# Delta rule in chunks of 128 tokens: the inverse's off-diagonal block added to u and w by halves

**Profiler page.** How to read it: one execution, slowest core, us unless ns; L and a number is a source line. 1 busy time by engine, 2 the same in 40 slices (tenths; PEclk the granted TensorE clock), 3 DMA queues, 4 the chain that set the end, 5 groups by cost and what they waited for, 6 DMA issues and landing times.

```text
span 2254.2 us, 36793 instructions
## 1 busy us (share of the span) xinstructions
PE 2240.9 (99%) x13428; PEld 1909.7 (85%) x13428; DVE 1617.6 (72%) x2420; ACT 1118.4 (50%) x1590; POOL 37.8 (2%) x55
## 2 busy tenths in 40 slices
PE   9999999999999999999999999999999999999998
PEld 8888878888888888888888888788888888888887
DVE  6877765877777778554578777668777877775555
ACT  6566554544444444444465665555444444444443
POOL 0000010000000000000000000100000000000000
PEclk9999999999999999999999999999999999999999
DMA  8544346555555556555544434456555555555553
GB/s 252 172 135 142 112 152 203 187 186 186 186 186 186 186 186 207 196 201 197 193 150 150 151 121 140 151 168 199 190 190 190 190 190 190 188 205 186 189 196 137
DMA packets 295944, 401.29 MB, mean 178 GB/s; under 512 B 9384, under 2 KB 269634, under 8 KB 284098
## 3 DMA queue, kind: packets, MB, share of 16 engines
q1 hardware_dynamic: 295572, 400.22, 53.8%
q10 hardware_dynamic: 302, 0.13, 0.0%
HBM read 398.24 MB, written 2.10 MB: 178 GB/s over the span
## 4 chain that ended last, share of the span: by engine, by line
PE 92%; DVE 4%; DVEq 1%; ACT 1%; issue 1%; POOL 0%; DMA 0%; ACTq 0%; POOLq 0%
PE ps L1751 28%; PE ps L1757 14%; PE ps L1791 10%; PE ps L1732 10%; PE ps L1734 10%; PE ps L1733 10%; PE ps L1793 5%; DVE w_lo L1343 1%; DVEq L1543 1%; PE ps L831 1%; DVE scratch L544 0%; PE ps L820 0%; PE ps L904 0%; DVE h_both L1365 0%; ACT scratch L416 0%
## 5 line engine op out<-in xcount | busy, mean ns | idle before, releaser
L1111 ACT ACTIVATE w_hi<-raw 128x1024 fp32r<-128x1024 f32 x740 | 780.9, 1060 | 975.4 <-PE ps L1757 522.6
L1343 DVE TENSOR_TENSOR w_lo<-raw,w_hi 128x1024 fp32r<-128x1024 f32 x744 | 894.3, 1222 | 438.0 <-ACT w_hi L1111 431.1
L1751 PE MATMUL ps<-h_both,w_hi 128*128 128x512 f32 x2816 | 885.5, 396 | 0.9 <-DVE h_both L1365 0.9
L1757 PEld LDWEIGHTS ps<-h_both,w_lo 128*128 128x128 f32 x2816 | 529.1, 188 | 124.9
L1757 PE MATMUL ps<-h_both,w_lo 128*128 128x256 f32 x2816 | 553.8, 278 | 0.0
L1751 PEld LDWEIGHTS ps<-h_both,w_hi 128*128 128x128 f32 x2816 | 428.8, 189 | 1.4 <-issue 1.4
L1791 PE MATMUL ps<-h_both,w_hi 128*128 128x512 f32 x1152 | 420.6, 406 | 0.0
L1732 PE MATMUL ps<-w_hi,h_both 128*128 128x512 f32 x960 | 377.1, 393 | 0.4 <-DVE w_lo L1343 0.4
L1734 PE MATMUL ps<-w_hi,h_both 128*128 128x512 f32 x960 | 374.0, 390 | 0.0
L1733 PE MATMUL ps<-w_lo,h_both 128*128 128x512 f32 x960 | 374.0, 390 | 0.0
L1793 PE MATMUL ps<-h_both,w_lo 128*128 128x256 f32 x1152 | 322.7, 280 | 0.0
(11 more groups left out here) (227 smaller groups left out, 1190.9 us busy)
## 6 DMA issues: line engine op xcount, KB each, us to landing
raw<-in_ffn_w_up SPq DMA_DIRECT2D x88, 2048.0 KB, 8.0
raw<-in_ffn_w_down SPq DMA_DIRECT2D x44, 2048.0 KB, 7.8
raw<-in_w_in SPq DMA_DIRECT2D x37, 2048.0 KB, 8.2
raw<-in_w_out SPq DMA_DIRECT2D x64, 512.0 KB, 6.3
x<-in_x SPq DMA_DIRECT2D x8, 256.0 KB, 6.3
raw<-in_w_in SPq DMA_DIRECT2D x4, 512.0 KB, 7.1
scratch<-in_norm_mix_post SPq DMA_DIRECT2D x2, 1024.0 KB, 9.7
scratch<-in_norm_ffn_post SPq DMA_DIRECT2D x2, 1024.0 KB, 9.9
```

Of the source, the lines that this page charges most:

```text
L1111: act.activation(weight_part(w_hi, q, s), raw_part(l, q, s), ACT.Copy).then_inc(hi_done, 1)
L1343: dve.tensor_tensor(weight_part(w_lo, q, s), raw_part(l, q, s), weight_part(w_hi, q, s).bitcast(F32), ALU.subtract).then_inc(lo_done, 1)
L1751: pe.matmul(ps[:, up_bank(q - P_UP, i), :], w_hi[:, own(q, s), c:c + P], h_both[:, k, :, :].rearrange("p a n -> p (a n)"), start=k == 0, s ...
L1757: return pe.matmul(ps[:, up_bank(q - P_UP, i), 0:T], w_lo[:, own(q, s), c:c + P], h_hi[:, k, :], start=False, stop=True, skip_group_check= ...
```

**Timings so far.**

| | before |
|---|---|
| median of 3 runs | 2256.13 us |
| profiled execution: its own time | 2256.04 us |
| profiled execution: span of the trace | 2254.2 us |
| TensorE matmul busy (PE) | 2240.9 us, 99% |
| weight load busy (PEld) | 1909.7 us, 85% |
| VectorE busy (DVE) | 1617.6 us, 72% |
| ScalarE busy (ACT) | 1118.4 us, 50% |
| chain that ended last | PE 92%, DVE 4% |
| granted TensorE clock, mean | 0.999 |

**Task.**

```
DN_CHUNK = 64;  N = T // C
gc = jnp.cumsum(g, axis=2)                     # inside a chunk
decay = exp(where(causal, gc_i - gc_j, -inf))
lmat = where(strict, (kb @ k.T) * decay, 0)
tinv = unit_lower_inverse(lmat)                # (I + lmat)^-1, by squarings
u = tinv @ vb;  w = tinv @ (kb * eg)           # eg = exp(gc)
a_intra = (q @ k.T) * decay
def step(S, xs):                               # S is 128x128 a head, from zero
    v_new = u_n - w_n @ S
    o_n = q_n @ S + a_n @ v_new                # q_n = q * eg
    S = S * c_n + k_n.T @ v_new                # k_n = k * exp(g_last - gc)
    return S, o_n
```

**Modification.** The state and the output now work on chunks of 128 tokens (t), while the inverse is still formed for blocks of 64. Decays are cumulated over 128 tokens, and the attention matrix of each chunk gets its off-diagonal block, from eight more products of k with q and k with k. The missing block of the inverse is applied in two stages: the parts of u and w that need only the diagonal blocks come first, and after copies by VectorE and ScalarE, smaller products add the rest to the same banks. With two chunks, and a state that begins at zero, each head has one update of the state, without decay, and w and the decayed q are made for the second chunk alone. The pieces of projection between the products keep their total for a group.

```diff
 FILL_FULL = dict(turned=8, normed=2, products=2, n_turned=1, residual=(1, 1, 1, 1, 1), step=(1, 1, 1, 1, 2), uw=2,
-                 states=(0.5, 0.5, 0.5, 0.5), steps=(0.5, 0.5, 0.5), out=2.5, end=0)
+                 added=1.5, state=1, ws=1, out=2.5, end=0)
...
-    c[:, C_U:C_U + P] = same & (i <= j)
+    c[:, C_U:C_U + P] = i <= j
+    c[:, C_ODD:C_ODD + P] = (same & (i <= j)) | (i // CH > j // CH)
...
+            act.wait_ge(sem("far_arg"), v)
+            act.activation(late(eg_row), late(ps[:, 2, :]), ACT.Exp).then_inc(sem("eg_spread"), 1)
+            act.activation(far(e2), far(gb), ACT.Exp).then_inc(sem("far_decayed"), 1)
...
-            act.wait_ge(sem("w_done"), v)
-            for c in range(2):
-                ins = act.activation(w_of[:, :, c, :], halves(ps[:, W_BANKS[c], :])[:, :, c, :], ACT.Copy)
-            ins.then_inc(sem("w_copied"), 1)
             act.wait_ge(sem("uw_done"), v)
-            act.activation(u_m, ps[:, 5, :], ACT.Copy).then_inc(sem("u_copied"), 1)
+            for h in range(2):
+                r, n = half_rows(h), slice(256 * h, 256 * (h + 1))
+                ins = act.activation(u_m[r, n], ps[r, 5, n], ACT.Copy)
+            ins.then_inc(sem("u_begun"), 1)
+            act.wait_ge(sem("uw_added"), v)
+            for h in range(2):
+                r, n = half_rows(1 - h), slice(256 * h, 256 * (h + 1))
+                ins = act.activation(u_m[r, n], ps[r, 5, n], ACT.Copy)
+            ins.then_inc(sem("u_copied"), 1)
+            more(12)
+            act.wait_ge(sem("state_done"), v)
+            act.activation(state, ps[:, 3, 0:256], ACT.Copy).then_inc(sem("state_ready"), 1)
...
+            def since(dst, c, at):
+                rows = half_rows(c)
+                dve.tensor_tensor(dst, halves(ps[:, 2, :])[rows, :, at, :],
+                                  GC[rows].unsqueeze(2).broadcast_to([CH, 4, CH]), ALU.subtract)
             for c in range(2):
-                rows = slice(CH * c, CH * (c + 1))
-                dve.tensor_tensor(chunk(gb, c), halves(ps[:, 2, :])[rows, :, c, :],
-                                  GC[rows].unsqueeze(2).broadcast_to([CH, 4, CH]), ALU.subtract)
+                since(chunk(gb, c), c, c)
             dve.drain()
-            dve.tensor_scalar(packed(e1), packed(gb), 0.0, None, ALU.max)
-            dve.tensor_scalar(packed(e2), packed(gb), 0.0, None, ALU.min)
-            dve.drain().then_inc(sem("decay_arg"), 1)
+            dve.scalar_tensor_tensor(packed(gb), packed(gb), -1.0, packed(gb), ALU.mult, ALU.min).then_inc(sem("decay_arg"), 1)
             dve.tensor_scalar(vec[:, 4, :], ps[:, 5, 0:4], -2.0 * EPS * HD, EPS * EPS * HD, ALU.mult, ALU.add)
+            for c in range(2):
+                since(far(gb)[half_rows(c)], c, 1 - c)
+            dve.drain()
+            dve.scalar_tensor_tensor(far(gb), far(gb), -1.0, far(gb), ALU.mult, ALU.min).then_inc(sem("far_arg"), 1)
...
-                    dve.tensor_tensor(packed(attn), packed(ps[:, 7, :]), packed(e2), ALU.mult).then_inc(sem("attn_ready"), 1)
+                    for c in range(2):
+                        dve.tensor_tensor(halves(attn)[half_rows(c), :, c, :], chunk(ps[:, 7, :], c), chunk(e2, c),
+                                          ALU.mult)
+                if k == 1:
+                    dve.wait_ge(sem("far_decayed"), v)
+                    for h in range(2):
+                        r, of = half_rows(h), slice(2 * h, 2 * h + 2)
+                        dve.tensor_tensor(halves(attn)[r, of, 1 - h, :], far(ps[:, 7, :])[r, of, :], far(e2)[r, of, :],
+                                          ALU.mult)
+                        dve.memset(halves(attn)[half_rows(1 - h), of, h, :], 0.0)
+                    for m in range(4):
+                        r = half_rows(1 - m // 2)
+                        ins = dve.scalar_tensor_tensor(far(pw)[r, m, :], far(e2)[r, m, :], vec[r, 10, m:m + 1],
+                                                       far(ps[:, 7, :])[r, m, :], ALU.mult, ALU.mult)
+                    ins.then_inc(sem("attn_ready"), 1)
...
-            dve.memset(state, 0.0)
+
+            dve.wait_ge(sem("uw_done"), v)
...
+            dve.tensor_copy(far_inv, ps[:, 6, 0:2 * CH].rearrange("p (t n) -> p t n", t=2))
+            dve.tensor_copy(w_early, ps[:, 3, 0:P]).then_inc(sem("far_ready"), 1)
             more(10)
-            dve.drain().then_inc(sem("state_ready"), 2)
             if not last:
                 sums(2, 1)
-
+            dve.wait_ge(sem("uw_added"), v)
+            for c in range(2):
+                ins = dve.tensor_copy(w_late[:, :, CH * c:CH * (c + 1)],
+                                      ps[:, W_BANKS[c], 0:2 * CH].rearrange("p (h n) -> p h n", h=2))
+            ins.then_inc(sem("w_copied"), 1)
...
-            for n in range(4):
-                t, c = n // 2, n % 2
-                for h in range(2):
-                    m, b = 2 * h + t, c ^ h
-                    r = slice(CH * b, CH * (b + 1))
-                    dve.wait_ge(sem("ws_done"), 8 * v - 7 + 2 * n + h)
-                    dve.tensor_tensor(v_new[r, h * P:(h + 1) * P], mats(u_m)[r, m, :],
-                                      mats(ps[r, state_bank(b), :])[:, m, :],
-                                      ALU.subtract).then_inc(sem("v_new_ready"), 1)
-                if last and n == 0:
-                    more(11)
-                if not last and n < 3:
-                    taps(2, (1 + n,))
-                if not last and n == 3:
-                    more(11)
-                if n < 3:
-                    for h in range(2):
-                        dve.wait_ge(sem("state_add"), 6 * v - 5 + 2 * n + h)
-                        sh = state[:, h * P:(h + 1) * P]
-                        dve.scalar_tensor_tensor(sh, sh, gate_g[:, 5 + (c ^ h), 2 * h + t:2 * h + t + 1],
-                                                 ps[:, 3 + 4 * h, 0:P], ALU.mult,
-                                                 ALU.add).then_inc(sem("state_ready"), 1)
-                    dve.drain()
+            dve.wait_ge(sem("ws_done"), v)
+            dve.tensor_tensor(v_new.rearrange("p (h n) -> p h n", h=2), late(u_m),
+                              ps[:, 6, 0:256].rearrange("p (h n) -> p h n", h=2),
+                              ALU.subtract).then_inc(sem("v_new_ready"), 1)
...
+            def crossed():
 
                 for m in range(4):
                     for c in range(2):
-                        ins = pe.matmul(halves(ps[:, banks[c], :])[:, m, c, :], mats(w)[CH * c:CH * (c + 1), m, :],
-                                        chunk(r, c)[:, m, :], start=m == 0, stop=True, skip_group_check=True)
+                        right = q_s if c == m // 2 else k_s
+                        ins = pe.matmul(far(ps[:, 7, :])[rows(c), m, :], halves(k_s)[:, m, c, :],
+                                        halves(right)[:, m, 1 - c, :], start=False, stop=True, skip_group_check=True)
+                return ins
+            def late_w(h, c, w, right, start):
+
+                for d in range(2):
+                    pe.matmul(ps[rows(d), W_BANKS[c], CH * h:CH * (h + 1)], w[:, CH * d:CH * (d + 1)], right,
+                              start=start, stop=True, skip_group_check=True)
+
+            def u_and_w():
+
+                for m in range(4):
+                    for c in range(2):
+                        ins = pe.matmul(ps[rows(c), 5, m * P:(m + 1) * P], chunk(inv, c)[:, m, :],
+                                        vb[rows(c), m * P:(m + 1) * P], start=m == 0, stop=True, skip_group_check=True)
+                    h, t = m // 2, m % 2
+                    pe.matmul(ps[rows(h), 6, CH * t:CH * (t + 1)], far(pw)[rows(1 - h), m, :],
+                              chunk(inv, 1 - h)[:, m, :], start=t == 0, stop=True, skip_group_check=True)
+                for h in range(2):
+                    m = 2 * h + 1
+                    for c in range(2):
+                        late_w(h, c, mats(kbeg)[rows(c), m, :], chunk(inv, c)[:, m, :], h == 0)
+                for h in range(2):
+                    m = 2 * h + 1
+                    ins = pe.matmul(ps[rows(h), 3, 0:P], chunk(inv, h)[:, m, :], mats(kbeg)[rows(h), m, :], start=True,
+                                    stop=True, skip_group_check=True)
+                return ins
+
+            def add_early():
+
+                for h in range(2):
+                    late_w(h, 1 - h, w_early[rows(h)], far_inv[rows(h), 1, :], False)
+                for t in range(2):
+                    for h in range(2):
+                        m = 2 * h + t
+                        ins = pe.matmul(ps[rows(1 - h), 5, m * P:(m + 1) * P], far_inv[rows(h), t, :],
+                                        mats(u_m)[rows(h), m, :], start=False, stop=True, skip_group_check=True)
                 return ins
 
...
-            diagonal(7, k_s, q_s).then_inc(sem("qk_done"), 1)
+            diagonal(7, k_s, q_s)
+            crossed().then_inc(sem("qk_done"), 1)
...
```

(194 more changed lines are left out.)

**Outcome.** Slower: a run takes 0.59% more time than it did.

The changed kernel takes 2269.22 us, the median of 4 runs (2268.43 to 2269.96), against 2256.01 us for the kernel before on the same chip. The ratio is 1.0059, with a 95% interval of 1.0041 to 1.0076: slower, by 13.2 us. The prediction was 2253.0 us, between 2247 and 2259.

What follows compares the result with a forecast made beforehand. TensorE was taken to bound the kernel. Smaller products were to gain 2.4 to 8 us over six groups, against 2 us of VectorE stall, leaving about 3 us of gain: 2253.0 us, range 2247 to 2259 us.

Steps and rivals of the forecast that it cites:

- That TensorE bounds the kernel, and the pieces keep their total: Whole kernel: TensorE's matmuls busy 99% of the span; projection pieces unchanged, so only small products and uncovered waits move time.
- The sum of the small products: Delta rule on TensorE: 7.5 us a group before, 6.1 to 7.1 us after; six groups gain 2.4 to 8 us.
- first stage of u and w: TensorE's first products for u and w, with twelve small ones at 0.05 to 0.11 us: 2.1 to 2.75 us a group.
- ten full products: TensorE, three places in a group: products of 128 columns at 0.22 to 0.25 us, about 2.7 us with switches.
- VectorE's added work in the second step of the inverse: About eight more small operations, 1.5 to 2 us, mostly absorbed by later steps: stall 0.3 us a group, 2 us in all.
- The longer pieces cover the fewer waits: State part: VectorE loses about as much work as it gains, and longer projection pieces cover the waits; no loss priced.
- The strongest way to the other side: VectorE's lag delays next update and weights' low parts, 1.5 us each: 9 us lost, 4 gained, 2261 us; slower-by-over-0.2% chance 0.17.

**Why the prediction was wrong.**

The main cause of the measured time is an order of work on ScalarE and VectorE. ScalarE's tail is its work for the next group: a table load, the silus (activations) of the next q and k, the begin of the third convolution and the copy of gate rows. The change put it behind the copy of the state. VectorE's last taps (sums of that convolution) and its piece 11 (its share of a piece of the projection, which needs those gate rows) changed sides around the subtraction that gives `v_new`: piece 11 went ahead of it and the taps behind. TensorE then waited 15.4 us for the subtraction and before its turns (transpositions), in the first two groups of each layer, and its clock fell to 0.50 for stretches that lost 3.6 us more. With these two orders put back, and every matmul left as in the change, the kernel took 2246.9 us instead of 2269.2: the orders cost 22.3 us, and without them the change gains 9.2 us.

The two traced executions lie 21.4 us apart, and waits and clock make 19.0 us of it. The rest arises at the same places: in the second group of the first layer TensorE loses 5.2 us to the changed order where the waits come to 4.5 us, at full clock. Why a wait costs TensorE a little more than its own length was not tested.

**That TensorE bounds the kernel, and the pieces keep their total: right.** Where the waits were taken away, only the small products were left to move the time.

**The sum of the small products: right in direction, too small.** The prediction priced a group at 6.1 to 7.1 us against 7.5 us. The timeline after has 1.7 us for the first stage of u and w, 0.9 for the added one, about 2.3 for the ten full products with their switches and 0.5 for the products that cross the two blocks: 5.4 us, a gain of 2.1 us a group and about 13 us in all, against 2.4 to 8 us. The most mis-sized term is the first stage: 2.1 to 2.75 us were given and 1.7 measured, as the products for the missing block of the inverse run beside those for u. (Its products as they are priced add up to 1.9 to 2.6 us; the prediction does not say what the rest is.) The ten full products follow, with 2.7 us given and 2.3 measured. The runs agree: the 9.2 us gained with the orders put back, and 4.4 us of waits still in the inverse, make 13.6 us.

**VectorE's added work in the second step of the inverse: right in kind, too small.** A stall of 0.3 us a group, 2 us in all, was forecast, because the later steps would absorb most of 1.5 to 2 us. The work took 1.9 us, and TensorE waited 1.1 us in four of six groups, 4.4 us. Moved to the fourth step, with nothing else changed, it gave 2268.9 us, the same time, because a wait for a weight and more time at the low clock took the place of the one removed.

**"The longer pieces cover the fewer waits": the step that failed.** It compared the work of VectorE before and after and found it equal. It did not ask in which order the queues of ScalarE and VectorE come to it. In the second group, ScalarE began its tail at 241.4 us before the change, 12 us ahead of the last products of the state; after it, at 253.1 us, 3.7 us before the last products were due (256.8 us). The time was then set by 4.6 us of ScalarE's tail and a 3 us run of taps on VectorE, while the pieces of projection that should cover them are 1.4 us each between the last stages, and 3.5 us before the turns. Moving the tail forward on ScalarE alone gave 2257.2 us, and moving only the subtraction ahead of piece 11 gave 2273.7 us, more than the change itself.

**The strongest way to the other side** was named as a lag of VectorE from the second step of the inverse, 2261 us. That lag cost 4.4 us of waits. The larger loss also came through VectorE, but from the order of ScalarE's tail and of VectorE's own work behind it, which the prediction did not name.

**What to carry to other kernels.**

When a chain of steps is shortened, list for every engine what stood between those steps and where it stands now; work that had hidden in the gaps (a table load, the start of the next group) can end up behind the chain's last value. Price the path through the queues, not the sum of the work: here VectorE's busy time moved from 1617.6 to 1621.5 us and ScalarE's from 1118.4 to 1109.8 us, and the order cost 22.3 us. Nor is it enough to mend the wait that the profile names first: taking the subtraction out of it moved the wait to the next consumer of the same late tail.

**What the runs showed of the hardware.**

The granted clock did not follow the sum of the waits. In the changed kernel, with 15.4 us of waits around the state and the output (the longest 2.5 us), it lost 3.6 us, all in the first group of each layer, though the second group has the same wait of 2.5 us. With the subtraction moved ahead of piece 11 there were 16.4 us in longer waits (up to 3.3 us, each soon followed by a second), and it lost up to 12.2 us. At a clock of 0.50 the pairs of projection take 0.64 us instead of 0.35 us.

ScalarE's table load took 1.28 us. It started 0.03 us behind the end of the copy before it (252.71 + 0.38 to 253.12 us), and the next silu 0.01 us behind its own end (253.12 + 1.28 to 254.41 us). The Trainium skill, "ScalarE: Activation LUTs", section "What ACT_TABLE_LOAD costs", gives 1283 ns for the load, which agrees, and about 1380 ns of drain on top. No such gap is seen here on either side, and the measurement decides.

Products on 64 rows and 64 columns at different places of the array overlap well: 22 of them, with 64 or 128 columns to stream, filled 1.5 us, 0.07 us each. Before the change 16 products of the first stage took 2.0 us, 0.13 us each.
